# MLP down projection of a two-block transformer kernel, computed as a two by two block product with seven products

**Trace summary.** One profiled execution on the slowest core, in us unless ns is written; L12 is line 12 of the kernel. 1 busy time (PEld: TensorE's weight loads), 2 busy tenths in 40 slices (PEclk: granted clock), 3 DMA queues, 4 the chain that ended last, 5 costly groups with the idle time before them and its releaser, 6 DMA issues.

```text
span 1500.9 us, 18350 instructions
## 1 busy us (share of the span) xinstructions
PE 1459.0 (97%) x7071; PEld 1185.4 (79%) x7071; DVE 735.1 (49%) x1117; ACT 454.7 (30%) x928; POOL 922.9 (61%) x365
## 2 busy tenths in 40 slices
PE   3999999999999999999999999999999999999998
PEld 3888877778888888888898754689779888888886
DVE  6997156563741111212262877532416555455655
ACT  3101134342520110102142466543414423333214
POOL 1857553445755656656567997266244989788653
PEclk9999999999999999999999999999999999999999
DMA  9875221232323232232243200133023323232121
GB/s 351 298 275 190 97 84 58 83 113 84 113 99 112 84 106 91 96 101 86 84 148 113 84 29 1 56 106 120 28 85 125 128 85 113 85 112 85 57 91 78
DMA packets 94099, 162.59 MB, mean 108 GB/s; under 512 B 3597, under 2 KB 44481, under 8 KB 94017
## 3 DMA queue, kind: packets, MB, share of 16 engines
q1 hardware_dynamic: 90896, 155.20, 30.4%
q10 hardware_dynamic: 3121, 6.26, 1.3%
HBM read 159.35 MB, written 2.10 MB: 108 GB/s over the span
## 4 chain that ended last, share of the span: by engine, by line
PE 85%; DVE 9%; ACT 3%; DMA 2%; issue 1%; POOL 1%; DVEq 0%; SPq 0%; ACTq 0%; POOLq 0%
PE bank L819 26%; PE bank L821 25%; PE bank L820 25%; DVE bank L1903 2%; DMA ada_w<-in_w_ada 1%; DVE smx L2269 1%; DVE x L1899 1%; PE bank L1255 1%; PE bank L1312 1%; PE bank L1331 1%; DVE bank L1899 1%; PE bank L1091 1%; DVE m L1899 1%; ACT junk L1442 1%; PE bank L1103 1%
## 5 line engine op out<-in xcount | busy, mean ns | idle before, releaser
L692 POOL TENSOR_TENSOR w_lo<-w_raw,w_hi 128x2048 fp32r<-128x2048 f32 x111 | 517.4, 4662 | 9.2
L690 POOL TENSOR_SCALAR w_hi<-w_raw 128x2048 fp32r<-128x2048 f32 x111 | 215.9, 1945 | 469.6 <-DMA w_raw<-in_w_in 112.2
L819 PE MATMUL bank<-ht_hi,w_hi 128*128 128x512 f32 (+1 forms) x1200 | 442.8, 369 | 0.4 <-DVE ht_lo L1899 0.3
L821 PE MATMUL bank<-ht_lo,w_hi 128*128 128x512 f32 (+1 forms) x1200 | 440.1, 367 | 0.0
L820 PE MATMUL bank<-ht_hi,w_lo 128*128 128x512 f32 (+1 forms) x1200 | 440.0, 367 | 0.0
L819 PEld LDWEIGHTS bank<-ht_hi,w_hi 128*128 128x128 f32 x1200 | 226.5, 189 | 41.3 <-issue 2.7
L821 PEld LDWEIGHTS bank<-ht_lo,w_hi 128*128 128x128 f32 x1200 | 226.4, 189 | 37.0
L820 PEld LDWEIGHTS bank<-ht_hi,w_lo 128*128 128x128 f32 x1200 | 226.6, 189 | 36.8 <-issue 0.5
L1903 DVE SCALAR_TENSOR_TENSOR uc<-bank,par,uc 128x511 f32<-128x511 f32 x88 | 66.0, 750 | 128.1 <-ACT uc L1841 125.3
L1899 DVE TENSOR_TENSOR facc<-bank,facc 128x512 f32<-128x512 f32 x64 | 44.3, 692 | 115.0 <-PE bank L821 111.4
L821 PE MATMUL bank<-w_lo,hq_hi 128*128 128x512 f32 x256 | 99.6, 389 | 0.0
(11 more groups left out here) (299 smaller groups left out, 2222.1 us busy)
## 6 DMA issues: line engine op xcount, KB each, us to landing
w_raw<-in_w_in SPq DMA_DIRECT2D x27, 1024.0 KB, 5.1
ada_w<-in_w_ada SPq DMA_DIRECT2D x48, 512.0 KB, 7.1
w_raw<-in_w_up SPq DMA_DIRECT2D x22, 1024.0 KB, 4.9
w_raw<-in_w_mlp_in SPq DMA_DIRECT2D x16, 1024.0 KB, 5.4
w_raw<-in_w_mlp_out SPq DMA_DIRECT2D x16, 1024.0 KB, 5.0
w_raw<-in_w_out SPq DMA_DIRECT2D x8, 1024.0 KB, 5.0
w_raw<-in_w_mem_kv SPq DMA_DIRECT2D x8, 1024.0 KB, 5.2
dn_raw<-in_w_down SPq DMA_DIRECT2D x16, 512.0 KB, 4.8
```

The lines of the kernel that those rows point to most:

```text
L690: g.tensor_scalar(w_hi[:, r], w_raw[:, r], 1.0, 1.0, ALU.mult, ALU.mult).then_inc(slab_hi, 1)
L692: g.tensor_tensor(w_lo[:, r], w_raw[:, r], w_hi[:, r].bitcast(F32), ALU.subtract).then_inc(slab_split, 1)
L819: inc_free(pe.matmul(o, ah, bh, start=start, stop=False))
L821: return pe.matmul(o, ah, bl, start=False, stop=stop)
```

**Old kernel.**

- median of 3 runs: 1503.41 us (1502.89 to 1505.89)
- span of the profiled execution: 1500.9 us
- TensorE matmul busy: 1459.0 us, 97%, 7071 instructions
- VectorE busy: 735.1 us, 49%
- ScalarE busy: 454.7 us, 30%
- GpSimd busy: 922.9 us, 61%
- granted TensorE clock, mean: 0.998
- chain that ended last, share of TensorE: 85%

**Reference program.**

```python
h2 = modulate(rms_norm(x, g_pre_mlp[l]), sh2, sc2)
ff = jnp.square(jax.nn.relu(h2 @ w_mlp_in[l])) @ w_mlp_out[l]
x = x + gt2[:, None, :] * rms_norm(ff, g_post_mlp[l])
...
# second block, D_FF_2 = 2816: mixer, cross attention on mem, gated feed-forward
x = x + rmsnorm(conv_gated_ffn(h, w_up, ffn_dw, ffn_dw_b, w_down), norm_ffn_post)
```

**Change tried.** The 16 groups of 256 hidden features of the first MLP are taken in 7 pairs, and the last two groups are computed with their down projection as before. For a pair, the 512 x 512 activation block and the 512 x 1024 weight block are each cut two by two, and the pair's part of the down projection is made of seven products P1 to P7 of sums and differences, of 12 matmuls each. The weight differences (T1 to T4) are made by VectorE (two) and GpSimd (two); for the first pair GpSimd makes all four. ScalarE makes the high parts of 14 of the 16 up slabs and of the pairs' down weights; GpSimd makes the low parts. The buffers of the pairs lie over the memory's `mt_hi`, `mt_lo` and `mem_k`, which SyncE stores to HBM ahead of the MLP and loads back behind it. Lines that begin with `#` name the engine.

```diff
+MLP_STEPS = ("P1", "even", "P7", "P6", "P2", "P5", "P4", "P3", "odd")
+MLP_LAST_STEPS = ("P1", "even", "P7", "odd", "P6", "P2", "P5", "P4", "P3")
+MLP_TILES = 2 * len(MLP_STEPS)
+MLP_DOWN = 4 + MLP_TILES * FF1_PAIRS
...
+        def follows(u):
+            return u not in (0, FF1_PAIRS)
...
+        SUMS = ((T1, T3, B11), (T3, B22, T3), (T2, B22, T1), (T4, B21, T2))
...
# SyncE
+            for j in range(3):
+                mlp_up(j)
+            for m in range(MT):
+                for h in range(2):
+                    Tile(turned("memnt", m, h)).wait_taken(sp)
+            for j, a in enumerate((mt_hi, mt_lo)):
+                sp.dma_start(kept_mt[:, j], a[:].bitcast(F32).rearrange("p k n -> p (k n)")).then_inc(memory_kept, 16)
+            for j in range(2):
+                Tile(memory_tile(j)).wait_taken(sp)
+            sp.dma_start(kept_k, mem_k[:, 0:4].rearrange("p k n -> p (k n)")).then_inc(memory_kept, 16)
+            sp.wait_ge(memory_kept, 16 * 3)
+            for h in range(2):
+                down_pair(0, h, wo, 2 * h)
+            for i in range(FF1_PAIRS):
+                for j in (2 * i + 3, 2 * i + 4):
+                    if j < FF1_J:
+                        mlp_up(j)
+                if i + 1 < FF1_PAIRS:
+                    for h in range(2):
+                        down_pair(i + 1, h, wo, 4 * (i + 1) + 2 * h)
+            for c in range(2):
+                load(raw4, wo[:, 4 * FF1_PAIRS:4 * FF1_PAIRS + 4, 512 * c:512 * c + 512])
+            down_tile(FF1_PAIRS - 1, "P3", 1).wait_full(sp)
+            sp.wait_ge(mlp_joined, 2)
+            for j, a in enumerate((mt_hi, mt_lo)):
+                sp.dma_start(a[:].bitcast(F32).rearrange("p k n -> p (k n)"), kept_mt[:, j]).then_inc(mt_back, 16)
+            sp.dma_start(mem_k[:, 0:4].rearrange("p k n -> p (k n)"), kept_k).then_inc(k_back, 16)
...
# GpSimd
+            def split_down(u, w):
+                at = len(DN_ORDER) * u + DN_ORDER.index(w) + 1
+                g.wait_ge(dn_cast, at)
+                g.tensor_tensor(dn_lo[:, w], dn_raw[:, w], dn_hi(w).bitcast(F32), ALU.subtract).then_inc(dn_split, 1)
+
+            def weight_sum(u, k):
+                o, a, b = SUMS[k]
+                if k == 0:
+                    g.wait_ge(dn_loaded[0], 32 * (u + 1))
+                    if follows(u):
+                        down_tile(u - 1, "P5", 1).wait_full(g)
+                else:
+                    g.wait_ge(t_made, 4 * u + k)
+                if k == 1:
+                    g.wait_ge(dn_loaded[1], 32 * (u + 1))
+                g.tensor_tensor(dn_raw[:, o], dn_raw[:, a], dn_raw[:, b], ALU.subtract).then_inc(t_made, 1)
+
+            def split_up(j):
+                r = (S0["mlp"] + j) % RING
+                g.wait_ge(mlp_slab_hi, j - 1)
+                g.tensor_tensor(w_lo[:, r], w_raw[:, r], w_hi[:, r].bitcast(F32), ALU.subtract).then_inc(slab_split, 1)
+
+            for j in range(2):
+                split(S0["mlp"] + j)
+            for i in range(FF1_PAIRS):
+                if not follows(i):
+                    weight_sum(i, 0)
+                split_down(i, B11)
+                split_up(2 * i + 2)
+                for k in (2, 3) if follows(i) else (1, 2, 3):
+                    weight_sum(i, k)
+                split_down(i, T3)
+                if i == FF1_PAIRS - 1:
+                    split_up(2 * i + 3)
+                split_down(i, T2)
+                split_down(i, B21)
+                if i < FF1_PAIRS - 1:
+                    split_up(2 * i + 3)
+                for w in (T1, T4, B22):
+                    split_down(i, w)
+            for c in range(2):
+                split(S0["mlp"] + FF1_J + c)
...
# TensorE
-            def mlp_quarter(q):
-                t0 = T0["mlp"] + 16 * q
-                for c in range(2):
-                    if q == 0 and c == 0:
-                        features_by_halves(t0, "nt2")
+            LEFT, RIGHT = 0, 2 * P
+            ROWS_OF = {"P1": (hf_hi[:, 0], hf_lo[:, 0], LEFT), "P7": (hf_hi[:, 0], hf_lo[:, 0], RIGHT),
+                       "P2": (hf_hi[:, 1], hf_lo[:, 1], LEFT), "P4": (hf_hi[:, 1], hf_lo[:, 1], RIGHT),
+                       "P5": (s1_hi, s1_lo, 0), "P6": (s2_hi, s2_lo, 0), "P3": (s4_hi, s4_lo, 0)}
+
+            def product(u, name):
+                w = WEIGHT_OF[name]
+                pe.wait_ge(dn_split, len(DN_ORDER) * u + DN_ORDER.index(w) + 1)
+                wh, wl = (a.rearrange("p (k n) -> p k n", k=2) for a in (dn_hi(w), dn_lo[:, w]))
+                ah, al, c0 = ROWS_OF[name]
+                for m in range(2):
+                    t = down_tile(u, name, m)
+                    t.wait_free(pe)
+                    c = slice(c0 + m * P, c0 + m * P + P)
+                    for k in range(2):
+                        ins = mm3(t.ap[:], ah[:, k, c], al[:, k, c], wh[:, k], wl[:, k],
+                                  k == 0, k == 1)
+                    ins.then_inc(t.full, 1)
+
+            features_by_halves(T0["mlp"], "nt2", DC)
+            for i in range(FF1_PAIRS):
+                for step in MLP_STEPS if i < FF1_PAIRS - 1 else MLP_LAST_STEPS:
+                    if step in ("even", "odd"):
+                        narrow(mlp_tiles(2 * i + 2 + (step == "odd"))[0], ht_hi, ht_lo, True)
                     else:
-                        features(t0 + 4 * c, 2, ht_hi, ht_lo)
-                rows_of_1024(t0 + 8, lambda s: Tile(t0 + 4 * s + 3).wait_taken(pe), hq_hi, hq_lo,
-                             by_rows=q == FF1_Q - 1)
-
-            for q in range(FF1_Q):
-                mlp_quarter(q)
+                        if step in ("P1", "P6"):
+                            all_taken(mlp_tiles(2 * i + (step == "P6")))
+                        product(i, step)
+            all_taken(mlp_tiles(FF1_J - 2) + mlp_tiles(FF1_J - 1))
+            w = {}
+            for h, m in BY_ROWS:
+                if h not in w:
+                    w[h] = wv(slab(), 4)
+                tokens_tile(Tile(T0["mlp"] + MLP_DOWN + 4 * h + m), *w[h], 0, m, True, True, ht_hi, ht_lo)
+                if m == NT - 1:
+                    state["owed"] += 1
+            pe.wait_ge(mt_back, 16 * 2)
...
# ScalarE
-            def relu_quarter(q, t0, i=None):
-                for m in range(DC + 1):
-                    if m < DC:
-                        t = Tile(t0 + m, i, 16)
-                        t.wait_full(act)
-                        act.wait_ge(part_f32, q * DC + DC + m - 1)
-                        st.done(act.activation(hr[:, m % 2], t.ap[:], ACT.Relu), hr_ready)
-                    if m:
-                        act.wait_ge(part_f32, q * DC + DC + m)
-                        st.done(act.copy(hq_hi[:, m - 1], Tile(t0 + m - 1, i, 16).ap[:]), part_hi)
-
-            with st.loop(FF1_Q - 1, {"part_hi": DC, "hr_ready": DC}) as i:
-                relu_quarter(i, T0["mlp"], i)
-            relu_quarter(FF1_Q - 1, T0["mlp"] + 16 * (FF1_Q - 1))
-            last = T0["mlp"] + 16 * (FF1_Q - 1) + 8
-            post_and_norm(1, last, "nt3", ht_hi, 0)
+            left, right = slice(0, 2 * P), slice(2 * P, T)
+
+            def cast_down(u, w):
+                if w == B11:
+                    act.wait_ge(dn_loaded[0], 32 * (u + 1))
+                    if follows(u):
+                        down_tile(u - 1, "P5", 1).wait_full(act)
+                else:
+                    act.wait_ge(t_made, 4 * u + {T1: 1, T3: 2, T2: 3, B21: 3, T4: 4, B22: 4}[w])
+                if w in (T1, T4):
+                    down_tile(u, "P1" if w == T1 else "P7", 1).wait_full(act)
+                st.done(act.copy(dn_hi(w), dn_raw[:, w]), dn_cast)
+
+            def mlp_slab(j):
+                n = S0["mlp"] + j
+                act.wait_ge(slab_loaded[n % RING], 16 * (n // RING + 1))
+                st.done(act.copy(w_hi[:, n % RING], w_raw[:, n % RING]), mlp_slab_hi)
+
+            def mlp_relu(j):
+                for c in range(2):
+                    t = Tile(mlp_tiles(j)[c])
+                    t.wait_full(act)
+                    if j:
+                        act.wait_ge(squared, 2 * (j - 1) + c + 1)
+                    st.done(act.activation(hr[:, c], t.ap[:], ACT.Relu), hr_ready)
+
+            def mlp_even(j):
+                tiles = [Tile(t) for t in mlp_tiles(j)]
+                if j:
+                    down_tile(j // 2 - 1, "P5", 1).wait_full(act)
+                for c in range(2):
+                    act.wait_ge(squared, 2 * j + c + 1)
+                    st.done(act.copy(a21[:, c], tiles[c].ap[:, right]), mlp_hi)
+                    st.done(act.copy(hf_hi[:, 0, c, left], tiles[c].ap[:, left]), mlp_hi)
+                for c in range(2):
+                    act.wait_ge(mlp_sums, 3 * j + c + 1)
+                    st.done(act.copy(hf_hi[:, 0, c, right], tiles[c].ap[:, right]), mlp_hi)
+                    st.done(act.copy(s3[:, c], tiles[c].ap[:, right]), mlp_hi)
+
+            def mlp_odd(j):
+                tiles = [Tile(t) for t in mlp_tiles(j)]
```

(243 more changed lines are left out.)

87 lines of the change are left out of this document (23 added, 64 removed).

**Estimate beforehand.** The prediction took TensorE to bound the kernel: 1503 us, less 19 for removed matmuls, plus 93 of waits (84 between pairs, 9 at P5), gave 1577, taken as 1575 us. The range was 1548 to 1592 us.

**Effect.** The edit cost 5.8% of the run time.

With the change the kernel took 1592.07 us (median; 1590.38 to 1595.22), against 1504.53 us for the kernel before, measured beside it. The ratio is 1.0585, with a 95% interval from 1.0567 to 1.0602: 5.9% slower, 88 us. The profiled execution spans 1590.8 us.

A forecast was written before the change was run, and what follows sets the result against it.

The forecast's parts named there:

- The direction and the cause: Between pairs of the first MLP: ScalarE casts B11 behind the odd group, so TensorE stands; slower by over 0.2%, chance 0.92.
- GpSimd is not short of capacity: In each pair GpSimd has about 31 us of work against TensorE's 40; it is short of early inputs.
- The links of the chain: Between pairs, from relu of the odd group's last tile to B11's low part: 9.5 us, nearly 10 with handovers.
- The even slab behind P1: After P1: it covers only 2.7 us, while GpSimd needs 4.6 us for the slab's low part; another 1.9 us.
- The wait at P5: Ahead of P5: the low part of T1 may come late, by some 1.5 us in six pairs, 9 us.
- The removed matmuls: In the seven pairs: seven products instead of eight take away 12 matmuls each, 84 in all, 18.9 us.
- the sum's end: End of the last pair: the sum 1503 - 19 + 93 = 1577 us held no wait there.
- the memory buffers: Both ends of the MLP: stores and loads, 2.5 MB each way, should lie mostly under TensorE's work.

**Why the prediction missed.**

- **The direction and the cause were right.** The forecast was 1575 us, and slower with a chance of 0.92, because ScalarE casts B11, the weight block of the first product P1, only behind its work on the odd feature group, so that TensorE stands at P1 of every pair. The kernel took 1592.07 us, and TensorE stood 10.2 us at P1 in each of the seven pairs: 71 us, the main cause of the 88 us. With the casts of B11 and of the even slab (the up weights of the next even feature group) moved ahead of the odd group and nothing else, the kernel took 1512.94 us, and 79 of the 88 us were back. That GpSimd is not short of capacity was right too: with all four weight differences of each pair made by GpSimd, 4.8 us more work for it in a pair, TensorE still stood 10.2 us at P1, and the kernel took 1598.0 us.
- **The links of the chain were right.** The forecast had relu 0.6, square 0.7, VectorE 4.0, casts 0.8 and 1.05, low part 2.4, nearly 10 us with handovers. The trace has 10.2 us, 1 us of it handovers.
- **The even slab behind P1 was right in sum, by another way.** The forecast put a further wait of 1.9 us there. The trace has 1.6 us, and hardly any of it is a wait: P1 itself ran at half clock behind the long wait and took 4.2 us instead of 2.7, and the even group's first matmul then started at most 0.2 us late. The even group starts when GpSimd has its slab, 14.5 us behind the odd one, either way. Moving B11's cast alone showed how firmly the two stand together: the kernel then took 1589.93 us, with seven waits of up to 10.2 us at the slab, and at P1 only one of 2.0 us.
- **The wait at P5**, the product that needs the low part of the weight difference T1, was forecast at 1.5 us in six pairs; it was 1.3 us in a pair (11.5 us of waits less the 10.2), 1.9 in the first. One pair took 54.55 us; the terms of the forecast give 40.5 for 180 matmuls, 12 and 1.5, 54.0 together.
- **The removed matmuls** count as forecast: 84 of 0.227 us, 19 us. In the kernel with the casts of B11 and of both up slabs moved ahead and VectorE's joins put last, where most of the waits are gone, 7.7 us of them came through (1496.23 us).
- **The step that failed is the sum's end.** The sum was 1503 - 19 + 93, with nothing for the end of the last pair: of that region the prediction considered only the memory buffers, and put them under TensorE's work (there it was right). But in the last pair VectorE joins sums and splits the last four feature tiles before it empties the bank of P5, which P3 needs. TensorE waited 8.8 us for it, and the 12 matmuls of P3 then ran at half clock, 5.2 us instead of 2.7. About 5 of the 8.8 us come from a second thing without a term in the sum: two of VectorE's additions stood behind a GpSimd operation (see the last section). These 11 us, 1.1 us by which the kernel before was slower beside the changed one than 1503.41, and 2 to 3 us of small errors in seven pairs make up the 15 us between 1577 and 1592. The upper bound, 1592, was missed by 0.07 us; without the missing term the time would have been some 11 us lower, well inside the range.

The end of the MLP, as VectorE's timeline shows it (`facc` and `p_sum` hold the product sums, "bank" operands are in PSUM):

```profile
803.42 0.69 DVE L2048 TENSOR_TENSOR facc<-bank,facc 128x512 f32<-128x512 f32 x1 [0.67 <-PE bank L913]
804.14 6.47 DVE L2048 TENSOR_TENSOR facc<-facc,p_sum 128x512 f32<-128x512 f32 x2
810.65 2.87 DVE L2048 TENSOR_TENSOR p_sum<-p_sum 128x512 f32<-128x512 f32 x4
813.62 3.08 DVE L2048 TENSOR_TENSOR ht_lo<-bank,ht_hi 128x512 fp32r<-128x512 f32 x4
816.81 1.49 DVE L2048 TENSOR_TENSOR facc<-bank,facc 128x512 f32<-128x512 f32 x2
```

and TensorE's, where the wait ends:

```profile
817.65 0.77 PE L911 MATMUL bank<-dn_hi_all,s_hi 128*128 128x512 f32 x1 [8.83 <-DVE facc L2048]
818.21 0.63 PE L912 MATMUL bank<-dn_hi_all,s_lo 128*128 128x512 f32 x1
818.64 0.63 PE L913 MATMUL bank<-dn_lo,s_hi 128*128 128x512 f32 x1
```

Everything from 804.14 to 816.81 stands ahead of the two operations at 816.81, which empty P5. When they were put right behind those that empty P2, and the joins last, in a kernel that also cast the odd slab earlier, the wait for `facc` was gone (1496.23 us).

**What to carry to other kernels.**

When a pipeline is rearranged, follow the first thing that each stage needs through the program order of every engine that makes it, and ask what stands ahead of it there: an engine busy 60% of the time cost 71 us because its input came behind another engine's unrelated work. Expect a moved wait to stop at the next late input (B11, then the slab) and move all of them together. Follow the chain past the last round as well: there the engine that sums has no next round to hide its joins in, and what frees a PSUM bank has to come first. Look there also for additions from SBUF beside GpSimd work: they made up 5 of the 8.8 us of that wait.

**What the runs showed of the hardware.**

**A VectorE operation with both inputs in SBUF waited for GpSimd.** At the end of the MLP two such additions, which take 0.69 us elsewhere, took 6.47 us together; the second ran from 805.67 to 810.62. GpSimd's timeline beside it:

```profile
803.18 1.92 POOL L756 TENSOR_SCALAR w_hi<-w_raw 128x2048 fp32r<-128x2048 f32 x1
805.18 4.88 POOL L758 TENSOR_TENSOR w_lo<-w_raw,w_hi 128x2048 fp32r<-128x2048 f32 x1
```

GpSimd's operation ended at 810.06, and the addition 0.56 us later; the first addition took twice its time as well, up to the second one's start at 805.67, which is 0.57 us behind the end of the GpSimd operation of 803.18. The same was seen with both casts moved ahead (VectorE's line from the chain that ended last, GpSimd's from its timeline):

```profile
726.81 4.91 DVE p_sum L2051
```

```profile
726.32 4.83 POOL L758 TENSOR_TENSOR w_lo<-w_raw,w_hi 128x2048 fp32r<-128x2048 f32 x1
```

The additions with one input in PSUM kept their 0.69 us, as the one at 803.42, beside the GpSimd operation of 803.18. TensorE's wait for `facc` follows this cost in all four kernels that have VectorE in this order. The six additions from SBUF at this place take 4.29 us undisturbed. They took 3.80 us more with B11's cast alone moved, 5.05 more with the change as it stands, and 6.59 more both with the two casts moved and with all four differences on GpSimd; the waits were 7.57, 8.83, 10.36 and 10.36 us. What is left is 3.8 us in each. So 5 of the 8.8 us are this. The Trainium skill, "SBUF — State Buffer", section "SBUF: two separate sides", has VectorE operations with two SBUF inputs and GpSimd operations share a port pair by an exclusive lock, held for the whole instruction; the trace agrees.

**The clock fell in the waits and came back behind them.** TensorE's windows around the wait at 486 to 496 us, with the change as it stands:

```profile
470.00:485.00 15.00, 15.00 (x68) 12.43 (x67) 8.67 (x14) 2.69 (x8) 1.19 (x1) 1.00 0.42 140
...
490.00:496.00 6.00, 0.00 (x0) 0.00 (x0) 4.06 (x10) 4.85 (x7) 2.68 (x2) 0.50 0.00 0
496.00:499.00 3.00, 2.94 (x7) 2.39 (x8) 0.01 (x1) 0.00 (x0) 3.00 (x1) 0.51 0.33 56
499.00:510.00 11.00, 10.99 (x48) 8.76 (x48) 2.08 (x3) 3.55 (x4) 10.92 (x6) 1.00 0.24 81
```

At 0.50, which is 1.2 GHz, matmuls of 512 columns start 0.427 us apart; at 1.00 (2.4 GHz) 0.227 us. The Trainium skill, "TensorE: Matmul & The Clock Gate", section "Wait — 56ns, not 53.3ns?", gives 426.7 ns and 215.7 ns for the two; the first agrees, the second is 5% under what these fp32r matmuls took. A short wait can cost the clock too: with the casts moved ahead, the first pair's wait of 2.1 us at P5, which followed waits of 2.0 and 1.4 us, left nine matmuls at 0.54 mean granted clock. The clock also fell where TensorE waited for nothing: in the profile with the change, between 176 and 180 us, the granted clock was 0.50, behind 32 matmuls of one column; in the profile of the kernel before it was 1.00 there.
